# The last row factors by root and reciprocal, and four rows weighted on GpSimd, in a hybrid decoder layer

## The diff under test

Four things are changed at the end of the kernel.

- The rows multiplied by the weight on GpSimd and by the factor on ScalarE are 8, 10, 11 and 13, instead of 10 and 12. The product goes into one of two other buffers (GM) and from there, scaled, back into H1. GpSimd starts on a row when its add is done, before the factor exists.
- The factors of rows 12 to 15 come from ScalarE's square root and VectorE's reciprocal, instead of GpSimd's power. ScalarE's first root, on a constant, is at item 24.
- For row 15, whose sum of squares comes in two halves, VectorE turns the first half into the bias of the root.
- VectorE's `finish` does rows 0 to 7, 9, 12, 14 and 15. Row 11 is no longer finished between the adds of rows 12 and 13, and row 12 is written before row 13.

```diff
+        GM = [BIG[:, o // 2: o // 2 + 2048].bitcast(F32) for o in (off_QP, off_QP + 4096)]
+        GM_ROWS = (8, 10, 11, 13)
...
# ScalarE
             def scale_out(i):
-                act.wait_ge(p_gm.h, (i - 8) // 2)
-                act.wait_ge(p_rs3.h, 17 + i)
-                a_out.on(act.activation(out=H1[i], in_=H1[i], func=AF.Copy, scale=st4[:, 2, i % 4:i % 4 + 1]))
+                act.wait_ge(p_gm.h, GM_ROWS.index(i) + 1)
+                if i < 12:
+                    act.wait_ge(p_rs3.h, 17 + i)
+                else:
+                    act.wait_ge(v_rs4.h, i - 11)
+                a_out.on(act.activation(out=H1[i], in_=GM[GM_ROWS.index(i) % 2], func=AF.Copy, scale=st4[:, 2, i % 4:i % 4 + 1]))
...
+                if ii == 24:
+                    act.wait_ge(p_const.h, 5)
+                    a_set.on(act.activation(out=root1[:], in_=eps1[:], func=AF.Sqrt))
...
-                        if i in (12, 15):
-                            scale_out({12: 10, 15: 12}[i])
+                        if i >= 12:
+                            act.wait_ge(a_ssq.h, 17 + i if i < 15 else 33)
+                            bias = eps1[:]
+                            if i == 15:
+                                act.wait_ge(v_half0.h, 1)
+                                bias = st4[:, 1, 1:2]
+                            ssq = st4[:, 0, i % 4:i % 4 + 1] if i < 15 else st4[:, 1, 3:4]
+                            a_sd.on(act.activation(out=st4[:, 1 if i < 15 else 0, i % 4:i % 4 + 1], in_=ssq, func=AF.Sqrt, scale=1.0 / D, bias=bias))
+                        if i in (9, 11, 13, 15):
+                            scale_out({9: 8, 11: 10, 13: 11, 15: 13}[i])
...
# VectorE
+            def last_rs(i):
+                if i == 12:
+                    dve.wait_ge(a_out.h, 1)
+                if i == 14:
+                    dve.wait_ge(a_out.h, 2)
+                if i == 15:
+                    dve.wait_ge(a_out.h, 3)
+                dve.wait_ge(a_sd.h, i - 11)
+                v_rs4.on(dve.reciprocal(out=st4[:, 2, i % 4:i % 4 + 1], in_=st4[:, 1 if i < 15 else 0, i % 4:i % 4 + 1]))
...
-                    if fb == 7 and 2 <= i < 12:
+                    if fb == 7 and 2 <= i < 10:
                         finish(i - 2)
-                    if fb == 7 and i in (12, 13):
-                        finish(11, slice(512 * (i - 12), 512 * (i - 12) + 512))
-            for i in range(13, 15):
-                finish(i)
+                    if fb == 7 and i == 10:
+                        finish(9)
+                    if fb == 7 and i == 13:
+                        last_rs(12)
+            last_rs(13)
+            finish(12)
+            last_rs(14)
+            dve.wait_ge(a_ssq.h, 32)
+            dve.wait_ge(v_rs4.h, 2)
+            v_half0.on(dve.tensor_scalar(out=st4[:, 1, 1:2], in0=st4[:, 0, 3:4], scalar1=1.0 / D, scalar2=EPS, op0=ALU.mult, op1=ALU.add))
+            finish(14)
+            last_rs(15)
             finish(15, slice(0, 512))
             finish(15, slice(512, 1024))
...
# GpSimd
+            def gain_row(i):
+                m = GM_ROWS.index(i)
+                if m == 0:
+                    pool.wait_ge(d_gf.h, 16)
+                    pool.wait_ge(t_up.h, 112)
+                if m >= 2:
+                    pool.wait_ge(a_out.h, m - 1)
+                pool.wait_ge(v_acc.h, 113 + i)
+                p_gm.on(pool.tensor_tensor(out=GM[m % 2], in0=H1[i], in1=gfin, op=ALU.mult))
...
-            for no in range(32):
+            for no in range(28):
...
+                if no - 16 in GM_ROWS:
+                    gain_row(no - 16)
...
-                if no in (26, 28):
-                    p_gm.on(pool.tensor_tensor(out=H1[no - 16], in0=H1[no - 16], in1=gfin, op=ALU.mult))
+            gain_row(13)
...
# SyncE
-            for i in list(range(12)) + [13, 12, 14]:
-                if i in (10, 12):
-                    sp.wait_ge(a_out.h, (i - 8) // 2)
+            for i in list(range(12)) + [12, 13, 14]:
+                if i in GM_ROWS:
+                    sp.wait_ge(a_out.h, GM_ROWS.index(i) + 1)
```

More of the change, by code:

```diff
@@ L104, in build_program @@
         dn = sb("dn", [128, 2, 16])
+        eps1, root1 = sb("eps1", [128, 1]), sb("root1", [128, 1])
         rc = sb("rc", [128, 2, 16])
@@ L293, in build_program @@
         t_op, v_h1, a_ssq, p_rs3, v_hn = sem("t_op"), sem("v_h1"), sem("a_ssq"), sem("p_rs3"), sem("v_hn")
-        p_vv3, p_sm, p_gm, a_out = sem("p_vv3"), sem("p_sm"), sem("p_gm"), sem("a_out")
+        p_vv3, p_gm, a_out, a_sd, v_half0, v_rs4, a_set = (sem("p_vv3"), sem("p_gm"), sem("a_out"), sem("a_sd"), sem("v_half0"),
+                                                         sem("v_rs4"), sem("a_set"))
         v_ls, v_lnd, t_lnx, v_lne = sem("v_ls"), sem("v_lnd"), sem("t_lnx"), sem("v_lne")
@@ L1266, in up_dve @@
                     v_ff.on(dve.tensor_tensor(out=FF[:, ii % 2, ft, :], in0=rl[:, ft % 2, :], in1=rl[:, ft % 2, :], op=ALU.mult))
+            def last_rs(i):
[7 more added lines that the diff above has]
+                v_rs4.on(dve.reciprocal(out=st4[:, 2, i % 4:i % 4 + 1], in_=st4[:, 1 if i < 15 else 0, i % 4:i % 4 + 1]))
             def finish(i, cols=slice(0, 1024)):
-                dve.wait_ge(p_rs3.h, 17 + i)
+                if i < 12:
+                    dve.wait_ge(p_rs3.h, 17 + i)
+                else:
+                    dve.wait_ge(v_rs4.h, i - 11)
                 v_out.on(dve.scalar_tensor_tensor(out=H1[i][:, cols], in0=H1[i][:, cols], scalar=st4[:, 2, i % 4:i % 4 + 1], in1=gfin[:, cols],
@@ L1409, in _ @@
             p_const.on(pool.memset(hTp.rearrange("p a t -> p (a t)"), 0.0))
+            p_const.on(pool.memset(eps1[:], EPS))
             for si, (wi, items) in enumerate(slots):
@@ L1435, in _ @@
                         load_w2(fb)
+                if no - 16 in GM_ROWS:
+                    gain_row(no - 16)
                 vv, rs = st4[:, 1, no % 4:no % 4 + 1], st4[:, 2, no % 4:no % 4 + 1]
-                pool.wait_ge(a_ssq.h, no + 1 if no < 31 else 33)
+                pool.wait_ge(a_ssq.h, no + 1)
                 if no >= 4:
@@ L1440, in _ @@
                         pool.wait_ge(v_hn.h, no - 3)
-                    elif no == 30:
-                        pool.wait_ge(a_out.h, 1)
                     else:
-                        pool.wait_ge(v_out.h, {31: 12}.get(no, no - 19))
+                        pool.wait_ge(v_out.h, no - 19)
                     pool.wait_ge(p_rs3.h, no - 3)
[L1446 to L1449, removed]
                 p_vv3.on(pool.tensor_scalar(out=vv, in0=st4[:, 0, no % 4:no % 4 + 1], scalar1=1.0 / D, scalar2=EPS, op0=ALU.mult, op1=ALU.add))
@@ L1611, in _ @@
             d_gf.on(sp.dma_start(out=gfin, in_=gfin_d), 16)
-            for i in list(range(12)) + [13, 12, 14]:
-                if i in (10, 12):
-                    sp.wait_ge(a_out.h, (i - 8) // 2)
+            for i in list(range(12)) + [12, 13, 14]:
+                if i in GM_ROWS:
+                    sp.wait_ge(a_out.h, GM_ROWS.index(i) + 1)
                 else:
-                    sp.wait_ge(v_out.h, {11: 12, 13: 13, 14: 14}.get(i, i + 1))
+                    sp.wait_ge(v_out.h, {9: 9, 12: 10, 14: 11}.get(i, i + 1))
                 d_y.on(sp.dma_start(out=y_out[128 * i:128 * (i + 1), :], in_=H1[i]), 16)
@@ L1619, in _ @@
                 cols = slice(512 * hf, 512 * hf + 512)
-                sp.wait_ge(v_out.h, 15 + hf)
+                sp.wait_ge(v_out.h, 12 + hf)
                 d_y.on(sp.dma_start(out=y_out[1920:2048, cols], in_=H1[15][:, cols]), 16)
```

## What the kernel has to compute

```python
def rms_norm(x, g):
    xf = x.astype(jnp.float32)
    y = xf * lax.rsqrt(jnp.mean(xf * xf, axis=-1, keepdims=True) + EPS)
    return (y * g.astype(jnp.float32)).astype(x.dtype)
...
        hn = rms_norm(h, g_mlp_norm[l])
        ff = jnp.square(jax.nn.relu(hn @ w_mlp_in[l]))
        h = h + ff @ w_mlp_out[l]
    return rms_norm(h, g_final)
```

## Where the time went without the edit

| what | before |
|---|---|
| median of 3 runs | 1068.64 us (1067.7 to 1074.71) |
| the profiled execution, its own time | 1071.85 us |
| its span, slowest core (core 7) | 1070.3 us |
| spans of all cores | 1059.1 to 1070.3 us |
| TensorE matmuls busy | 1003.0 us (94%) |
| VectorE busy | 604.1 us (56%) |
| ScalarE busy | 489.4 us (46%) |
| GpSimd busy | 190.5 us (18%) |
| granted TensorE clock, core 7 | 0.989 |

### One profiled run, no edit

One profiled execution on the slowest core, in us unless ns is written; L12 is line 12 of the kernel. 1 busy time (PEld: TensorE's weight loads), 2 busy tenths in 40 slices (PEclk: granted clock), 3 DMA queues, 4 the chain that ended last, 5 costly groups with the idle time before them and its releaser, 6 DMA issues.

```text
span 1070.3 us, 17507 instructions; the slowest of 8 cores (1059.1 to 1070.3 us)
## 1 busy us (share of the span) xinstructions
PE 1003.0 (94%) x5362; PEld 474.0 (44%) x5362; DVE 604.1 (56%) x938; ACT 489.4 (46%) x653; POOL 190.5 (18%) x321
## 2 busy tenths in 40 slices
PE   3989999999999998999896999999999999999995
PEld 1444545455444454554332444444444444444442
DVE  2685456425431335887964655555555555555577
ACT  4644356566766767999961321111111111111144
POOL 2112035003300131104311231010101010100025
PEclk9999999999999999999998999999999999999998
DMA  8988244324412236405849494222222223130024
GB/s 270 318 225 259 82 134 116 100 73 137 134 36 55 66 71 120 115 21 148 188 132 145 82 116 79 40 40 40 40 40 40 40 29 51 19 62 0 1 119 197
DMA packets 72569, 106.49 MB, mean 99 GB/s; under 512 B 25088, under 2 KB 46208, under 8 KB 71936
## 3 DMA queue, kind: packets, MB, share of 16 engines
q1 hardware_dynamic: 38592, 79.56, 25.0%
q0 software_dynamic: 16128, 20.98, 12.7%
q10 hardware_dynamic: 17760, 4.84, 3.6%
HBM read 104.44 MB, written 17.63 MB: 114 GB/s over the span
## 4 chain that ended last, share of the span: by engine, by line
PE 80%; DVE 6%; issue 6%; DMA 3%; ACT 3%; POOL 1%; ACTq 0%; DVEq 0%; SPq 0%; POOLq 0%
PE ps_JB L775 20%; PE ps_SA L793 19%; PE ps_JB L676 10%; PE ps_SA L615 9%; PE ps_OB L638 8%; PE ps_JB L671 4%; PE ps_SA L758 4%; ACT sb_BIG L893 2%; PE ps_SA L676 1%; PE ps_TB L649 1%; DMA sb_BIG<-x_loc 1%; PE ps_SA L671 1%; PE ps_JB L638 1%; DVE sb_BIG L1312 1%; DMA sb_dn<-sb_BIG 1%
## 5 line engine op out<-in xcount | busy, mean ns | idle before, releaser
L893 ACT ACTIVATE sb_BIG<-ps_SA 128x1024 bf16<-128x1024 f32 (+1 forms) x288 | 277.9, 998 | 60.5 <-PE ps_SA L615 41.4
L793 PE MATMUL ps_SA<-sb_BIG 128*128 128x512 bf16 x1024 | 227.4, 379 | 4.0 <-DVE sb_BIG L1312 4.0
L775 PE MATMUL ps_JB<-sb_BIG 128*128 128x512 bf16 x1024 | 227.2, 379 | 0.5 <-ACT sb_BIG L924 0.5
L924 ACT ACTIVATE sb_BIG<-ps_JB 128x512 f32<-128x512 f32 x128 | 75.8, 596 | 329.3 <-PE ps_JB L775 326.7
L1312 DVE TENSOR_TENSOR sb_BIG<-ps_SA,sb_BIG 128x1024 f32<-128x1024 f32 x127 | 155.4, 1224 | 52.6 <-PE ps_SA L793 52.3
L615 PE MATMUL ps_SA<-sb_BIG 80*128 80x512 bf16 (+3 forms) x640 | 174.1, 353 | 9.3 <-ACT sb_BIG L893 7.8
L1266 DVE TENSOR_TENSOR sb_BIG<-sb_BIG 128x512 bf16<-128x512 f32 x128 | 88.2, 692 | 130.7 <-ACT sb_BIG L924 130.7
L793 PEld LDWEIGHTS ps_SA<-sb_BIG 128*128 128x128 bf16 x1024 | 96.9, 98 | 129.0 <-issue 22.8
L775 PEld LDWEIGHTS ps_JB<-sb_BIG 128*128 128x128 bf16 x1024 | 100.1, 98 | 121.6 <-issue 1.0
L638 PE MATMUL ps_OB<-sb_BIG 128*128 128x512 bf16 (+3 forms) x512 | 133.7, 351 | 5.3 <-DVE sb_BIG L1230 5.0
L676 PE MATMUL ps_JB<-sb_BIG 128*128 128x512 bf16 x544 | 133.7, 378 | 3.1 <-DVE sb_BIG L1191 3.1
(11 more groups left out here) (142 smaller groups left out, 891.7 us busy)
## 6 DMA issues: line engine op xcount, KB each, us to landing
sb_BIG<-x_loc SPq DMA_DIRECT2D x48, 512.0 KB, 6.3
sb_BIG<-w_in SPq DMA_DIRECT2D x10, 1024.0 KB, 13.5
sb_BIG<-w_m POOLq DMA_DIRECT2D x64, 128.0 KB, 4.6
sb_BIG<-w_m POOLq DMA_DIRECT2D x32, 256.0 KB, 6.0
y<-sb_BIG SPq DMA_DIRECT2D x15, 512.0 KB, 2.8
sb_BIG<-r_scratch SPq DMA_DIRECT2D x16, 256.0 KB, 4.2
sb_BIG<-k_scratch SPq DMA_DIRECT2D x8, 512.0 KB, 5.2
k_scratch<-sb_BIG SPq DMA_DIRECT2D x24, 128.0 KB
```

Of the source, the lines that this page charges most:

```text
L775: ins = pe.matmul(JB[ft % 2][:], lhsT=W1B[fb % 2][:, k, ft * 128:(ft + 1) * 128], rhs=HN[:, k, 512 * tc:512 * (tc + 1)], start=(k == 0), s ...
L793: ins = pe.matmul(SA[ti % 2][:, half * 512:(half + 1) * 512], lhsT=FF[:, ii % 2, ft, 128 * ti:128 * (ti + 1)], rhs=W2B[:, fb % 2, ft, half ...
L893: a_exp.on(act.activation(out=PTb[:, wi % 3, 0:w], in_=SA[wi % 2][:, 0:w], func=AF.Exp, scale=0.125))
L924: a_rl.on(act.activation(out=rl[:, ft % 2, :], in_=JB[ft % 2][:], func=AF.Relu))
```

## Measured

The edit hardly moved the run time (+0.41%).

The change made the kernel slower by a small, measurable amount. Over 17 runs each, the kernel before took 1072.01 us and the changed one 1074.39 us (medians), 2.4 us more. The ratio is 1.0041, with a 95% interval of 1.0021 to 1.0061, so about 4.4 us (2.3 to 6.5); it leaves out the few runs in which part of the chip ran in a slower state, which the medians contain. The three runs of before that stood at the prediction had a median of 1068.64 us; with more runs the base itself lies 3.4 us higher. The profiled execution of the changed kernel took 1077.45 us, with a span of 1075.9 us on its slowest core (core 4; the other cores 1061.0 to 1074.1).

The account below looks back on a forecast made before the run. TensorE paces rows 8 to 11 by little, with VectorE lacking slack; after TensorE the factor chain, scalings and write set the end. -2.45 - 1.8 + 3, or -1.3 us, gives 1067.3 us, between 1064.6 and 1070.0.

Parts of the forecast that it names:

- The old pause of TensorE: Last two row groups: 2.45 us TensorE idle from late add 12 removed, as VectorE keeps only unstretched 1.22 us PSUM adds.
- The roots: After TensorE's end: ScalarE root and VectorE reciprocal replace GpSimd's power chain; last scaling about 6.0 us after instead of 7.8.
- The terms named: After TensorE's end: ScalarE's squares some 3.6 us, root and reciprocal 0.6, two half scalings 1.4, put at about 6.0.
- The two collisions: Gain multiplies of rows 8 and 10 beside VectorE's SBUF scaling and square: 1.2 to 2.4 us each, likely about 3 together.
- The case named for a slower kernel: Both collisions cost full 2.4 us, delay the relus, and row 13's ScalarE scaling lands last: near 1070.5 us.

## Review

### Why the prediction was wrong

The forecast was 1067.3 us, a gain of 1.3 us, and 1074.39 us was measured, 7.1 us more. Of this 3.4 us is the base: the three runs of before that were known had a median of 1068.64 us, and seventeen had 1072.01 us. The other 3.7 us is the sum of the changes: -1.3 us was forecast, and +2.4 us lies between the medians of 17 runs each (+4.4 us by the ratio of the runs, with an interval of 2.3 to 6.5). The steps that failed are the price of GpSimd's two new products, put at 3 us where they cost 4.2, and two terms put at nothing: TensorE's lower clock behind the pause, 1.5 us, and the longer write at the end, 1.7 us.

**Main cause.** GpSimd's two products by the weight, for rows 8 and 10, are started beside VectorE's operations with two inputs in SBUF. Each waits for VectorE's scaling to finish (3.26 us instead of 2.36) and then blocks the next square (2.83 us instead of 0.69), on all eight cores. VectorE's adds came up to 4.3 us later, TensorE paused 3.02 us, and it then ran part of its last 29 matmuls at the lower clock. With the two products left out (rows 8 and 10 without the weight) and everything else of the change kept, the adds of rows 9 to 11 were back at their old times, the end came 5.8 us earlier than in the changed kernel, counted from the add of row 8, and the kernel took 1067.34 us against 1072.81 for the one before (ratio 0.9958, 0.9936 to 0.9981). With nothing but the two products added to the kernel before, it became slower by 3.8 us (ratio 1.0035, 1.0013 to 1.0057). The page "SBUF — State Buffer" of the Trainium skill, section "Who interferes with whom", states that a VectorE instruction with two SBUF inputs contends with a GpSimd instruction that reads SBUF, and one with at most one SBUF input, outside the two-port modes, does not. The trace agrees: 2.83 us against 0.69 for the square, and 1.23 us for the add from PSUM beside a product.

Point by point, with times counted from the start of VectorE's add of row 8:

- **The old pause of TensorE, 2.45 us before row 14, goes: right.** The adds of rows 12 and 14 run beside the products of rows 11 and 13 unstretched, at 1.2 us. But it counted for less than the pause that opened before row 12.
- **The roots shorten the stretch behind TensorE by 1.8 us: right in size, by an uneven sum.** From the last matmul to VectorE's last operation it took 5.9 us instead of 7.8. ScalarE's root, 0.29 us, and VectorE's reciprocal, 0.16 us, replaced GpSimd's scale and power. The kernel before with only the two products added kept 7.8 us, so the gain belongs to the rest of the change; what part of it is the roots and what the new order of the rows was not tested. The terms named were 3.6 us until ScalarE's squares end, 0.6 for root and reciprocal and 1.4 for the scalings. These make 5.6 us, though the forecast wrote 6.0. The trace has 3.4, 1.1 and 1.4: the reciprocal of row 15 waited 0.4 us behind VectorE's scaling of row 14. That 6.0 came so near is luck. One more table load for the root, 1.28 us at 962 us of the span, lay in a pause of ScalarE.
- **The two collisions cost about 3 us together: mis-sized.** The place and the mechanism were right, and the prediction allowed 2.5 to 4.8. TensorE reached its fourth matmul of row 12, the first that needs the last square, at 13.3 us instead of 9.1, 4.2 us late. The estimate took the low part of its range, about 1.5 us for each; the traces show the product getting its turn right behind the scaling each time, ahead of the square, so VectorE paid 2.1 to 2.2 of the 2.36 us twice.
- **TensorE's clock: missing.** The sum took the matmuls of rows 12 to 15 at full speed. Behind the pause the granted clock was 0.50 for some 3 us, and 29 matmuls took 7.92 us, where 6.4 would be full speed (with the two products left out, 40 took 8.81 us with no pause). That is 1.5 us on the slowest core; on the eight cores these matmuls took 7.8 to 9.4 us. The trace of before had this in view: behind a pause of 2.44 or 2.45 us, the 16 matmuls took 3.68 us on core 7 and 5.12 us on core 0.
- **The last write: missing.** The forecast's sum stopped at VectorE's last scaling and left the write at its old length. It took 4.6 us instead of 2.9. ScalarE scales row 13 only behind row 15's squares, the write of row 14 stands behind it, and so three rows, 1.5 MB, went out only from 26.1 us on, 1.1 us before VectorE's last operation ended. With rows 13 and 14 not written it took 2.4 us; with row 13's write moved to ScalarE's queue, 4.1 us. So the amount is what costs, at about 390 GB/s, and the order about half a microsecond. In the kernel before the DMA engines were busy from 22.6 us on, 3.3 us before VectorE's end, and so had less left at that point.
- **The case named for a slower kernel** had three conditions: both collisions at full price, the relus delayed as well, and row 13's scaling last. The collisions came nearly to that. The last relu did start late, at 8.6 us instead of 7.0, but nothing waited for it: it had ended 1.2 us before VectorE took up its square, and in the kernel before with only the two products added it started at 7.6 us, with the adds at the same late times. Row 13's scaling ended 1.1 us before row 15's, and it cost by the writes it held back.

The sum from the rows of the two slowest cores, in us, is +4.24 for the late row 12, -2.67 for the old pause and smaller waits (from the fourth matmul of row 12 the last 29 took 9.10 in the kernel before, and 6.43 without waits), +1.49 for the clock, -1.88 for the stretch behind TensorE and +1.71 for the write: +2.89. The medians of the eight cores give +3.1 us. The prediction had +3 - 2.45 - 1.8. The measured differences of 2.4 us (medians) and 4.4 us (ratio, 2.3 to 6.5) lie on either side of it, and no cause outside the last stage was found or tested.

### What to carry to other kernels

Before moving an elementwise product to GpSimd, look at what VectorE does at that moment: beside adds from PSUM it was free, beside operations on two SBUF inputs it cost VectorE nearly its whole length, 2.1 us of 2.36. When an engine behind TensorE has no slack, count a delay there at TensorE, and add what the clock costs after the pause, here 1.5 us. When the computation at the end becomes faster, work out when each output is ready and how long the DMA engines need for what is left: here the chain became 1.9 us shorter, and the end came only 0.2 us nearer to TensorE's last matmul, as the writes took 1.7 longer.

### What the runs showed of the hardware

- The clock after a pause differs between cores that do the same work. In the kernel before, pauses of 2.44 and 2.45 us stood before the same 16 matmuls; on core 7 the granted clock stayed at 1.00 and on core 0 it fell to 0.50. The 16 matmuls took 3.68 us on six of the cores, and 5.12 and 5.30 us on cores 0 and 3. By stretch, core 0 of the kernel before (columns as above):

```profile
1041.00:1043.00 2.00, 1.00 (x5) 0.27 (x3) 2.00 (x1) 0.33 (x2) 1.92 (x2) 1.00 0.00 0
1043.00:1045.00 2.00, 0.55 (x2) 0.29 (x3) 2.00 (x4) 0.49 (x1) 0.77 (x2) 0.78 0.46 193
1045.00:1047.00 2.00, 2.00 (x7) 0.64 (x5) 1.75 (x2) 2.00 (x4) 0.92 (x2) 0.50 0.17 70
```

- On that core the end was only 0.4 us later for it (29.2 us from the add of row 8 against 28.9), though its last matmul came 1.4 us later: the stretch from there to VectorE's end was 6.7 us instead of 7.8. In the changed kernel this stretch is 5.9 us on most cores and gives back at most 0.2, so the loss went through: its last matmul came at 21.2 to 22.7 us and its end at 31.7 to 33.1 us.
- Whichever of the two engines comes second waits, and its wait shows in the trace as a longer operation and not as idle time: 3.26 us for a product of 2.36, 2.83 us for a square of 0.69.
